# Down as seven block products over all eight PSUM banks, in one encoder layer

**Profiler page.** How to read it: one execution, slowest core, us unless ns; L and a number is a source line. 1 busy time by engine, 2 the same in 40 slices (tenths; PEclk the granted TensorE clock), 3 DMA queues, 4 the chain that set the end, 5 groups by cost and what they waited for, 6 DMA issues and landing times. The chain is left out here.

```text
span 2677.2 us, 34138 instructions
## 1 busy us (share of the span) xinstructions
PE 2585.3 (97%) x11920; PEld 2115.3 (79%) x11920; DVE 1739.7 (65%) x2559; ACT 1122.1 (42%) x1588; POOL 586.2 (22%) x394
## 2 busy tenths in 40 slices
PE   7899899989999999999999999999999999999998
PEld 5778788767777777788888888878888888888887
DVE  6788867678888788744476666676566643434354
ACT  4433432266777677632343333343333322323232
POOL 4123200077777777700000000000000000000000
PEclk9999999999999999999999999999999999999999
DMA  6645641412131211156763222342222235656564
GB/s 242 185 170 177 219 149 67 111 45 62 44 82 48 59 44 48 64 169 210 234 189 118 74 90 74 122 150 92 75 90 74 90 134 143 196 158 206 146 209 125
DMA packets 239122, 333.66 MB, mean 125 GB/s; under 512 B 15888, under 2 KB 151568, under 8 KB 234032
## 3 DMA queue, kind: packets, MB, share of 16 engines
q1 hardware_dynamic: 233664, 313.45, 38.4%
q0 software_dynamic: 4544, 17.83, 1.8%
q10 hardware_dynamic: 816, 1.12, 0.1%
HBM read 240.07 MB, written 92.27 MB: 124 GB/s over the span
## 5 line engine op out<-in xcount | busy, mean ns | idle before, releaser
L2136 PE MATMUL banks<-z_hi,w_hi 128*128 128x512 f32 x1116 | 434.5, 389 | 2.3 <-DVE u L1710 1.8
L2136 PE MATMUL banks<-z_hi,w_lo 128*128 128x512 f32 x1116 | 434.2, 389 | 0.0
L2136 PE MATMUL banks<-z_lo,w_hi 128*128 128x512 f32 x1116 | 434.1, 389 | 0.0
L836 POOL TENSOR_TENSOR exp<-exp,exp 128x2048 f32<-128x2048 f32 x64 | 295.8, 4621 | 5.3
L865 POOL TENSOR_TENSOR y_rstd<-y_mean,neg_half 128x1 f32<-128x1 f32 x16 | 9.7, 605 | 1305.8 <-DVE y_mean L1865 1305.8
L1056 ACT ACTIVATE exp<-exp,neg_max 128x2048 f32<-128x2048 f32 x128 | 257.2, 2010 | 34.6 <-DVE neg_max L1583 33.4
L1968 PE MATMUL projected<-u_hi,pair_w_hi 128*128 128x512 f32 x616 | 243.5, 395 | 21.1 <-DVE u_f L1375 7.4
L1160 ACT ACTIVATE w_hi<-w_sum 128x512 fp32r<-128x512 f32 x176 | 111.0, 632 | 328.5 <-PE banks L2136 320.9
L2136 PEld LDWEIGHTS banks<-z_hi,w_hi 128*128 128x128 f32 x1116 | 209.5, 188 | 47.3 <-issue 2.8
L2136 PEld LDWEIGHTS banks<-z_lo,w_hi 128*128 128x128 f32 x1116 | 209.5, 188 | 43.5
L2136 PEld LDWEIGHTS banks<-z_hi,w_lo 128*128 128x128 f32 x1116 | 209.5, 188 | 43.3
(11 more groups left out here) (204 smaller groups left out, 5001.3 us busy)
## 6 DMA issues: line engine op xcount, KB each, us to landing
down_raw<-in_w_down SPq DMA_DIRECT2D x88, 512.0 KB, 4.4
pair_raw<-in_w_in SPq DMA_DIRECT2D x24, 1024.0 KB, 6.1
gate_raw<-in_w_gate SPq DMA_DIRECT2D x44, 512.0 KB, 4.5
up_raw<-in_w_up SPq DMA_DIRECT2D x44, 512.0 KB, 5.5
hidden_t<-hid_stage SPq DMA_DIRECT2D x88, 256.0 KB, 2.6
hid_raw<-hidden_t SPq DMA_DIRECT2D x88, 256.0 KB, 3.7
projected_t<-hi_out SPq DMA_DIRECT2D x36, 256.0 KB, 2.8
row_tile<-in_x SPq DMA_DIRECT2D x16, 512.0 KB, 6.1
```

The source lines that it names most:

```text
L836: nc.gpsimd.tensor_tensor(exp_0[:, slot_0], exp_0[:, slot_0], exp_1[:, slot_1], ALU.add).then_inc(mixed_ready, 1)
L2136: last = nc.tensor.matmul(c_bank[BANK_OF[k]], w_slot[k][w][:, kt], block[z][:, kt], start=(kt == 0 and t == 0 and k < 4), stop=(kt == 3 an ...
```

**Starting point.**

- time, median of 3 runs (lowest to highest): 2680.53 us (2679.77 to 2682.09)
- profiled execution, its time and its span: 2678.98 us, 2677.2 us
- PE busy: 2585.3 us, 97% of the span
- DVE busy: 1739.7 us, 65%
- ACT busy: 1122.1 us, 42%
- chain that ended last: PE in gate and up (L2136), in down (L2193): 29%, 18%
- granted TensorE clock, mean over the span: 0.992

**Reference program.**

```python
z = rms_norm(x, norm_ffn_g[l])
hid = jax.nn.silu(jnp.einsum('bsd,df->bsf', z, w_gate[l])) * jnp.einsum('bsd,df->bsf', z, w_up[l])
x = x + jnp.einsum('bsf,fd->bsd', hid, w_down[l])
return rms_norm(x, final_g)
```

**Change tried.** Down is now computed for pairs of hidden chunks, pairs of row blocks and the two halves of the columns, as seven block products q = 0 to 6, one after the other, each over 11 pairs: 77 chunks in place of 88. A chunk is still 24 matmuls: eight row tiles, one PSUM bank each, 3 parts. The four sums of hidden blocks that the products need are made by DVE during gate and up (`sum_hidden`) and stored beside the hidden blocks. Of the weights, two sets of sums (`t_1`, `t_2`) are made while products 0 and 1 run and stay in SBUF; the sums of products 3 and 4 are made in the raw tile. The split parts have three slots in place of two. Between products the banks are copied out or added into rows (`keep_first`, `add_product`), and products 1, 4 and 6 go on accumulating in the banks of the product before. The loops over down's chunks are written out. The load and split of the second half's first z block stand one step later, since `hid_odd_0` lies where that block goes.

```diff
+        hid_even = at(45056, "hid_even", [P, 2, BANK])
+        hid_odd = [at(65536, "hid_odd_0", [P, 6, BANK]), at(0, "hid_odd_1", [P, 6, BANK]), at(131072, "hid_odd_2", [P, 4, BANK])]
...
+        t_1 = [at(98304 + 2048 * j, f"t_1_{j}", [P, BANK]) for j in range(F_PAIRS)]
+        t_2 = [at(49152 + 2048 * j if j < 8 else 104448 + 2048 * j, f"t_2_{j}", [P, BANK]) for j in range(F_PAIRS)]
...
-        hid_dram = nc.dram_tensor("hidden_t", (F_CHUNKS, P, SEQ), FP32, kind="Internal").ap()
+        hid_dram = nc.dram_tensor("hidden_blocks", (7, F_PAIRS, P, 2, BANK), FP32, kind="Internal").ap()
...
+        DOWN = 7 * F_PAIRS
+        HID_BLOCK = (0, 1, 5, 3, 2, 4, 6)
+        W_LOADS = [n for n in range(DOWN) if n // F_PAIRS not in (2, 5)]
+        SUM_PRODUCTS = (0, 1, 3, 4)
...
@@ SP, the loads of down @@
+            def load_down(n):
+                q, j = n // F_PAIRS, n % F_PAIRS
+                if n >= 3:
+                    sp.wait_ge(f_lo_ready, 2 * (n - 3) + 2)
+                sp.dma_start(hid_raw[n % 3][:, :], hid_dram[HID_BLOCK[q], j].rearrange("p h t -> p (h t)")).then_inc(hid_places[n % 3][0], 16)
+                if n not in W_LOADS:
+                    return
...
@@ SP, ACT, DVE: gate and up up to the second half @@
+            gate_up_step(F_CHUNKS - 2, 0)
             split_placed_z(1, 0)
-            gate_up_step(F_CHUNKS - 2, 0)
...
@@ ACT @@
+            def keep_first(j):
+                act.wait_ge(y_ready, j + 1)
...
+                nc.scalar.activation(u_kept[:, j], y_bank[j], ACT.Copy).then_inc(p_0_ready, 1)
...
@@ DVE @@
+            def sum_hidden(step, pair, n, place, tiles=None):
+
+                a11, a21 = hid_even[:, 0], hid_even[:, 1]
+                a12, a22 = hid_odd[place][:, 0], hid_odd[place][:, 1]
+                s3, s1, s2, s4 = tiles or (hid_odd[place][:, 2 + i] for i in range(4))
...
+            def gate_up_step(step, slot, pair, place=0, later=None, next_sums=True):
...
                     if k == 0:
                         sum_weights(step + 1, 1 - slot, 1)
+                    if k == 1 and slot:
+                        sum_hidden(step, pair, 0, place)
...
-                hidden(step, 1)
+                hidden(step, 1, pair, slot, place)
+                if slot:
+                    for n in range(1, 4):
+                        sum_hidden(step, pair, n, place)
...
+            for n in range(2, DOWN):
+                q = n // F_PAIRS
+                split_hid(n)
+                split_down(n)
+                if q in (0, 1):
+                    sum_down(n)
+                if n + 1 < DOWN and (n + 1) // F_PAIRS in (3, 4):
+                    sum_down(n + 1)
+                if n % F_PAIRS == 1 and q >= 2:
+                    for j in range(8):
+                        add_product(q - 1, j)
...
@@ PE @@
+            def down_product(n, j):
+                q = n // F_PAIRS
+                if n % F_PAIRS == 0:
+                    if q == 0 and j >= 4:
+                        pe.wait_ge(silu_0_ready if j == 4 else combined, STEPS if j == 4 else 5 * STEPS - 5 + (U2, C21, C12)[j - 5] + 5)
+                    elif q == 1:
+                        pe.wait_ge(p_0_ready, STEPS + j + 1)
+                    elif q >= 2:
+                        pe.wait_ge(y_added, 8 * (q - 2) + j + 1)
+                fresh = n % F_PAIRS == 0 and q in (0, 2, 3, 5)
+                hid, down = hid_part[n % 3], down_part[n % 3]
+                for t, (h, w) in enumerate(((0, 0), (0, 1), (1, 0))):
+                    last = nc.tensor.matmul(y_bank[j], hid[h][:, j * P:(j + 1) * P], down[w][:, :], start=(fresh and t == 0),
+                                            stop=(t == 2), skip_group_check=True)
+                return last
...
+            for n in range(DOWN - 2):
+                down_chunk(n)
+            pe.wait_ge(f_lo_ready, 2 * DOWN)
+            for j in range(8):
+                down_product(DOWN - 2, j)
+                down_product(DOWN - 1, j).then_inc(y_ready, 1)
```

More of the change, by code:

```diff
@@ L361, in build, with weight_slot, weight_loads, weight_sums @@
         len_groups = groups_before(HEADS - 1, LATER.stop)
+        DOWN = 7 * F_PAIRS
+        HID_BLOCK = (0, 1, 5, 3, 2, 4, 6)
+        W_LOADS = [n for n in range(DOWN) if n // F_PAIRS not in (2, 5)]
+        SUM_PRODUCTS = (0, 1, 3, 4)
+        def weight_slot(n):
+            return W_LOADS.index(n) % 3
+        def weight_loads(n):
+            return W_LOADS.index(n) // 3 + 1
+        def weight_sums(n):
+            return sum(m // F_PAIRS in SUM_PRODUCTS for m in range(n + 1))
+        def tail_of(n):
+            return n % F_PAIRS == F_PAIRS - 1
+        def y_tile(i, j):
+            return j // 4 * 8 + 4 * i + j % 4
         m_loaded = [sem(f"m_loaded_{i}") for i in range(2)]
@@ L650, in _, with store_block, store_hid, store_first_sum @@
                     sp.dma_start(z_stage[:, :, :], z_dram[0, n - 10].rearrange("k p t -> p k t")).then_inc(z_loaded, 16)
-            def store_hid(half, step, chunk, b):
+            def store_block(half, step, pair, b, k, tile):
                 sp.wait_ge(hid_ready, 2 + 2 * step + b + 1)
-                sp.dma_start(hid_dram[bass.ds(chunk, 1), :, half * HALF + b * BANK:half * HALF + (b + 1) * BANK].rearrange("o p t -> p (o t)"),
-                             hid_stage[:, b]).then_inc(hid_stored[b], 16)
+                sp.dma_start(hid_dram[k, bass.ds(pair, 1), :, half].rearrange("o p t -> p (o t)"), tile).then_inc(hid_stored[0], 16)
+            def store_hid(half, step, pair, odd, place=0):
+                if not odd:
+                    store_block(half, step, pair, 0, 0, hid_even[:, 0])
+                    return
+                store_block(half, step, pair, 0, 1, hid_odd[place][:, 0])
+                store_block(half, step, pair, 1, 2, hid_odd[place][:, 1])
+                sp.wait_ge(pair_summed, 4 * N_STEPS + 4 * F_PAIRS * half + 4 * pair + 4)
+                sp.dma_start(hid_dram[3:7, bass.ds(pair, 1), :, half].rearrange("k o p t -> p (k o) t"), hid_odd[place][:, 2:6]
+                             ).then_inc(hid_stored[1], 16)
+            def store_first_sum(n, k, tile):
+                sp.wait_ge(pair_summed, 4 * N_STEPS + n)
+                sp.dma_start(hid_dram[k, 0, :, 0], tile).then_inc(hid_stored[1], 16)
             def load_z_next(k):
@@ L671, in load_z_next, with gate_up_step @@
                 sp.dma_start(dst, z_dram[1, k].rearrange("k p t -> p k t")).then_inc(z_loaded if k == 1 else block_placed[k], 16)
-            def gate_up_step(half, step, chunk, slot, next_chunk=None):
+            def gate_up_step(half, step, pair, slot, next_chunk=None, place=0):
                 if next_chunk is not None:
@@ L677, in gate_up_step @@
                     load_gate_up(next_chunk, slot)
-                store_hid(half, step, chunk, 0)
-                store_hid(half, step, chunk, 1)
+                store_hid(half, step, pair, slot, place)
             sp.wait_ge(z_ready, N_ROWS)
@@ L701, in _ @@
                 load_z_next(k)
-            store_hid(0, F_CHUNKS - 1, F_CHUNKS - 1, 0)
+            store_block(0, F_CHUNKS - 1, F_PAIRS - 1, 0, 1, hid_odd[1][:, 0])
             load_z_next(5)
             load_z_next(6)
[L705 to L735, removed]
+            store_block(0, F_CHUNKS - 1, F_PAIRS - 1, 1, 2, hid_odd[1][:, 1])
+            sp.wait_ge(pair_summed, 4 * N_STEPS + 4 * F_PAIRS)
@@ new lines, in _, with load_y_rows @@
+            sp.dma_start(hid_dram[3:7, F_PAIRS - 1, :, 0].rearrange("k p t -> p k t"), hid_odd[1][:, 2:6]).then_inc(hid_stored[1], 16)
+            with sp.Fori(0, F_PAIRS - 1) as pair:
+                gate_up_step(1, 2 * pair + F_CHUNKS, pair, 0, 2 * pair + 2)
+                gate_up_step(1, 2 * pair + 1 + F_CHUNKS, pair, 1, 2 * pair + 3, 1)
+            gate_up_step(1, STEPS - 2, F_PAIRS - 1, 0)
+            def load_y_rows(i, j):
+                if i:
+                    sp.wait_ge(y_added, 8)
+                at = P * y_tile(i, j)
+                sp.dma_start(y_rows[:, 8 * i + j], rows_dram[at:at + P, :]).then_inc(row_loaded[j], 16)
@@ new lines, in load_down @@
+            def load_down(n):
[4 more added lines that the diff above has]
+                if n not in W_LOADS:
+                    return
+                done = W_LOADS.index(n) - 3
+                if done >= 0:
+                    sp.wait_ge(f_lo_ready, 2 * W_LOADS[done] + 2)
+                    sp.wait_ge(w_sum_ready, 4 * STEPS + weight_sums(W_LOADS[done]))
+                place = down_raw[weight_slot(n)]
+                if q < 2:
+                    at = P * (2 * j + q)
+                    src, dst = w_down[0, at:at + P, :], place[:, :, :].rearrange("p c d -> p (c d)")
+                elif q == 3:
+                    src = w_down[0, 2 * P * j:2 * P * j + 2 * P, BANK:].rearrange("(c p) d -> p c d", p=P)
+                    dst = place[:, :, :]
+                else:
+                    at = P * (2 * j + 1)
```

(318 more changed lines are left out.)

151 lines of the change are left out of this document (97 added, 54 removed).

**Predicted.** PE was taken to bound the kernel where the change acts: 2680.5 us less 60 for the matmuls gives about 2620 us, with small tail savings and waits beside it. The range was 2613 to 2637 us in 8 cases of 10.

**Effect.** Change in run time: -2.2%.

The kernel with the change took 2621.97 us (median of 4 runs, 2616.84 to 2623.33), the kernel before beside it 2681.31 us. The ratio is 0.9777, with a 95% interval of 0.9765 to 0.979: 59.3 us less.

What follows compares the result with a forecast made beforehand.

Steps and rivals of the forecast that it cites:

- 60 us from 264 matmuls at 0.226 us: In down: 11 chunks of 24 matmuls go, the pace of one every 0.226 us stays, so 60 us less.
- The splits and sums of a chunk hide in its 5.4 us: In down: DVE needs 2.6 us a chunk for low parts and a sum, under half of PE's 5.4 us.
- The sums in gate and up have several microseconds to spare: In gate and up: four sums a pair of steps, 2.8 us, delay a u some 2 us, with several us left.
- 1 to 2 us for a wait: At the turn of the halves and the entry to down: an allowance of 1 to 2 us for PE waiting.
- The six seams are passed without a stop: Between down's products: DVE empties eight banks at about 0.69 us an add, ahead of PE's return after 5.4 us.
- A tail shorter by some 2 us: At the kernel's end: work on 512 columns in place of 1024 saves some 2 us.
- The way to be slower, VectorE late by 61 us in gate and up and 33 us at the seams: Sums on PE's path (61 us) and six seams stalled for eight adds (33 us): about 2714 us; slower had chance 0.04.

**Why the prediction was right.**

The main cause, shown from both sides: down issues 264 matmuls fewer at an unchanged pace. With 264 matmuls put back into the new kernel, and no other work, it took 2681.25 us, the time of before (2681.2 us beside it); with 264 left out of the old kernel that took 2621.67 us, the time of the change (2621.97 us). The forecast was 2620 us. That it came within 2 us is no further proof, as runs of the same kernel lay between 2616.84 and 2623.33 us.

- **60 us from 264 matmuls at 0.226 us.** Held. Down went from 479.0 to 420.1 us, and the two runs above price the 264 at 59.3 and 59.5 us. The pace was read from a count over a stretch (796 matmuls in 180 us); the mean of one, 389 ns in the rows, is of overlapping matmuls and would have given 103 us. On this the Trainium skill does not agree with the trace: its page "TensorE: Matmul & The Clock Gate", section "Back-to-back issue gap", gives about 216 ns for a lone matmul of 512 columns and about 131 ns in a sustained stream. The stream here, of float32r operands, runs at 227 ns at full granted clock, 5% above the first figure, and the measurement decides.
- **The splits and sums of a chunk hide in its 5.4 us.** Held: TensorE waited 0.7 us in all of down, once, for a block whose load is issued behind the store of the last pair's sums of hidden blocks; with those sums shrunk to one column this wait was gone.
- **The sums in gate and up have several microseconds to spare.** Held for the ordinary step: 300 us of gate and up hold 1325 matmuls before the change, after it, and with the sums of 20 of the 22 pairs shrunk to one column, while VectorE's work went 190.3, 207.7 and 195.0 us. It did not hold for the one step at the turn of the halves, where VectorE also splits new blocks of z, three of them in that step, and had already been late (stops of 0.16, 1.08 and 0.40 us before). There the three sums, 2.1 us, made one stop of 2.35 us, and the step took 23.7 us in place of 21.5. The prediction had left 1 to 2 us for a wait there and at the entry to down. With these three sums moved behind the splits the step took 21.5 us again, with the old stops to within 0.04 us.
- **The six seams are passed without a stop.** Held, and narrowly: at the two tightest seams VectorE freed the first bank 1.1 us and the last 1.6 us before TensorE wanted it. The prediction read two things wrong that cost nothing. It gave VectorE 5.4 us from TensorE's leaving a bank to its return, where seven other banks at 0.68 us leave 4.8, and it took eight adds at each of the six seams, where at the first ScalarE copies the banks, with 3.1 us to spare. With each add done twice at the other five the kernel took 2634.47 us, against the 2636 us forecast from these margins (a stop of some 3 us a seam).
- **A tail shorter by some 2 us.** It measured 2.5 us (9.8 to 7.3 us). An add of 512 columns in place of 1024 took 0.68 us in place of 1.22, a norm 0.75 in place of 1.28, which is 1.1 us of it; the rest was not taken apart. Against the tail stand the turn, 2.2 us, and the late load, 0.7 us, which in turn replaces the stop of 0.6 us that the kernel before made at the entry to down. These small terms cancel to within the scatter, which is why the measured gain is about the price of the matmuls alone.
- **The way to be slower, VectorE late by 61 us in gate and up and 33 us at the seams.** It did not come about: VectorE did 52 us more in gate and up (597.5 against 545.5 us), and all but 2.2 us of it was hidden. At the seams it is a real mechanism and not a distant one: the doubled adds, 5 x 8 x 0.6 = 24 us more of VectorE's work there, cost 12.5 us.

**What to carry to other kernels.**

Where one engine is busy without a gap, a change is worth what it takes from that engine, priced by its pace over a stretch (count by time, not the mean of one instruction); then look, at each place where work is added elsewhere, for the moment at which the busy engine will next want its result. An average busy share that leaves a third of the adding engine's time free says little about it: here three sums at the end of a pair of steps cost nothing in 20 of 22 pairs, 0.7 us in the last, where a load stood behind them, and 2.2 us in the one where VectorE was already late. A cheap proof that a count is the cause is to put the counted instructions back, alone, into the new kernel, and take as many out of the old one.

**What the runs showed of the hardware.**

After the stop of 2.35 us the granted clock of TensorE fell to half (the 1.2 GHz level) for a stretch, here in the windows view of the kernel after:

```profile
1784.20:1787.20 3.00, 3.00 (x8) 2.12 (x7) 3.00 (x4) 0.25 (x1) 0.00 (x0) 0.50 0.78 234
```

TensorE started 8 matmuls in 3 us there, where at full clock it starts 13. The drop showed in three of the four profiled executions that had the stop. It cost nothing that can be seen, since TensorE would have stood for VectorE anyway: in the run with the 264 matmuls put back, which had a stop of 2.35 us at the same place, the granted clock stayed at 1.00, stops of 1.06 and 0.42 us followed instead, and the step took 23.7 us as well.

Adds in a row are quicker than their mean length says: eight of them, each listed with 0.68 us, took 4.86 us, one every 0.60. The 1.6 us by which the last bank is free come in part from that: at 0.68 us each the eight would have taken 5.4 us and left 1.1.
